# Expert stage: gate and up products ahead of the prior tile's down product, plain tile loops, results stored from ScalarE

**Trace summary.** One profiled execution on the slowest core, in us unless ns is written; L12 is line 12 of the kernel. 1 busy time (PEld: TensorE's weight loads), 2 busy tenths in 40 slices (PEclk: granted clock), 3 DMA queues, 4 the chain that ended last, 5 costly groups with the idle time before them and its releaser, 6 DMA issues.

```text
span 744.2 us, 9174 instructions
## 1 busy us (share of the span) xinstructions
PE 608.0 (82%) x3069; PEld 334.8 (45%) x3070; DVE 262.7 (35%) x574; ACT 110.3 (15%) x289; POOL 26.9 (4%) x29
## 2 busy tenths in 40 slices
PE   0758998898999999999993767999989967769940
PEld 0424554554555555555453334554544533435510
DVE  1300103785475564422364211323232311213226
ACT  2101112243222222000121000101001000001002
POOL 1000000000000000000000300000000000000027
PEclk9987999999999999999998698999999988989985
DMA  8999630003626252903939789999999999999325
GB/s 325 405 409 418 264 112 1 1 0 114 255 85 256 85 226 100 354 0 126 313 114 395 296 295 374 362 339 362 343 364 368 365 370 366 359 361 359 130 77 192
DMA packets 69551, 186.76 MB, mean 251 GB/s; under 512 B 6062, under 2 KB 6602, under 8 KB 66316
## 3 DMA queue, kind: packets, MB, share of 16 engines
q1 hardware_dynamic: 65804, 172.16, 64.3%
q10 hardware_dynamic: 1984, 7.86, 2.6%
q0 software_dynamic: 1728, 6.29, 2.3%
HBM read 168.30 MB, written 18.01 MB: 250 GB/s over the span
## 4 chain that ended last, share of the span: by engine, by line
PE 53%; SPq 21%; DMA 11%; issue 6%; DVE 4%; ACT 2%; POOL 2%; DVEq 1%; POOLq 0%; ACTq 0%
PE bank L817 11%; SPq L550 9%; PE bank L952 8%; PE bank L886 6%; SPq L434 4%; DMA big<-in_w_in 4%; PE bank L966 3%; DMA big<-in_w_mod 3%; PE bank L871 3%; PE bank L873 3%; DMA big<-in_w_exp_up 3%; PE bank L680 2%; PE bank L682 2%; PE bank L651 2%; PE bank L789 2%
## 5 line engine op out<-in xcount | busy, mean ns | idle before, releaser
L952 PE MATMUL bank<-big,work 128*64 128x256 f32 x1280 | 158.4, 410 | 34.7 <-DMA big<-in_w_exp_up 22.5
L952 PEld LDWEIGHTS bank<-big,work 128*64 128x64 f32 x1280 | 104.9, 149 | 94.3 <-issue 52.5
L817 PE MATMUL bank<-hT,big 128*128 128x384 f32 x256 | 87.0, 488 | 1.7 <-ACT big L1456 1.7
L966 PE MATMUL bank<-big,work 128*64 128x512 f32 x320 | 73.1, 598 | 13.0 <-ACT work L1529 13.0
L817 PEld LDWEIGHTS bank<-hT,big 128*128 128x128 f32 x256 | 47.7, 190 | 36.1 <-ACT big L1456 3.6
L1327 DVE COPY hT<-bank 128x512 f32<-128x512 f32 x20 | 13.8, 692 | 99.8 <-PE bank L966 99.8
L1317 DVE TENSOR_SCALAR work<-work 128x256 f32<-128x256 f32 x20 | 5.9, 294 | 115.2 <-ACT work L1526 115.2
L966 PEld LDWEIGHTS bank<-big,work 128*64 128x64 f32 x320 | 22.2, 136 | 51.0 <-issue 38.4
L886 PE MATMUL bank<-big 128*128 128x512 f32 x96 | 41.4, 592 | 0.0
L1165 DVE RECIPROCAL big<-big 128x384 f32<-128x384 f32 x16 | 40.8, 2553 | 1.2
L680 PE MATMUL bank<-big,hT 128*128 128x512 f32 x48 | 26.4, 634 | 13.9 <-DMA big<-in_w_in 11.8
(11 more groups left out here) (203 smaller groups left out, 606.6 us busy)
## 6 DMA issues: line engine op xcount, KB each, us to landing
big<-in_w_exp_gate SPq DMA_DIRECT2D x16, 2048.0 KB, 14.9
big<-in_w_exp_up SPq DMA_DIRECT2D x16, 2048.0 KB, 19.2
big<-in_w_exp_down SPq DMA_DIRECT2D x16, 2048.0 KB, 14.6
big<-in_w_mod SPq DMA_DIRECT2D x12, 2048.0 KB, 12.4
big<-in_w_in SPq DMA_DIRECT2D x4, 2048.0 KB, 17.7
slots<-yTt ACTq DMA_DIRECT2D x3, 2048.0 KB, 29.7
slots<-hT SPq DMA_DIRECT2D x40, 128.0 KB, 9.4
work<-slots SPq DMA_DIRECT2D x38, 128.0 KB
```

Of the source, the lines that this page charges most:

```text
L817: i = mm(bank[:, 0:NTOK], w[:, k, c0:c0 + P], hT[:, k, :], start=(k == 0), stop=(k == KC - 1))
L952: i = mm(B[4 * w][SLOTS * g:SLOTS * (g + 1), 0:256], xeT[:, k % 4, k // 4, :], wgu[:, w, k, g * 256:(g + 1) * 256], start=(k == 0), stop=( ...
L966: i = mm(B[1][SLOTS * g:SLOTS * (g + 1), :], actT[:, f % 2, f // 2, :], wdn[:, f, g * 512:(g + 1) * 512], start=(f == 0), stop=(f == 3))
```

**Old kernel.**

| what | number |
|---|---|
| time, median of 3 runs | 744.92 us (744.23 to 745.59) |
| span of the profiled execution | 744.2 us |
| mean granted TensorE clock in it | 0.936 |
| PE busy | 608.0 us (82%) |
| DVE, ACT, POOL busy | 262.7, 110.3, 26.9 us |
| gate and up products, L952 | 1280 matmuls, 158.4 us |
| down products, L966 | 320 matmuls, 73.1 us |
| PE idle before L966 | 13.0 us, ended by ACT's copy (L1529) |
| PE idle before L952 | 34.7 us, of it 22.5 us ended by the up weights |
| stores of results, from issue to landing | 40 of 128 KB, median 9.4 us |

**Computes.**

```python
def hier_moe(h, ...):
    ...
    a = jnp.einsum('nd,edf->nef', t, w_gate)      # d = 1024, f = 512, 16 experts, float32
    u = jnp.einsum('nd,edf->nef', t, w_up)
    act = jax.nn.silu(a) * u * combine.astype(t.dtype)[..., None]
    y = jnp.einsum('nef,efd->nd', act, w_down)
    return y.reshape(b, s, d)
```

**Patch.** PE computes a tile's gate product, the transposes of the prior tile's activations, then the tile's up product; the prior tile's down product follows after the next rows' transposes. DVE and ACT loop over all tiles without regard to experts. Results go through one buffer instead of four and are stored by ACT's DMA queue. SP waits for the last down product of an expert (`t_y`), no longer for its copied result, before it reloads the down weights; a third and later tile's rows are loaded when the rows before them are transposed. The semaphores of the stores become one (`d_rows`).

```diff
@@ SP @@
-            def store(T2, row, buf, done):
-
-                sp.wait_ge(t_ye, T2)
-                for g in range(2):
-                    sp.dma_start(slots[bass.ds(row, SLOTS), g * 512:(g + 1) * 512], ye[SLOTS * g:SLOTS * (g + 1), buf, :]).then_inc(done, 16)
...
-                with sp.If(tiles < 3):
-                    sp.wait_ge(t_u, last)
-                    refill()
-                results(e, s, first, tiles)
                 with sp.If(tiles > 2):
-                    refill()
+                    with sp.Fori(2, tiles) as j:
+                        row = rows(first + j)
+                        sp.wait_ge(t_xeTp, sp.snap(first + j))
+                        load_tile(row, s, 1, d_xmore)
+                sp.wait_ge(t_u, last)
+                load_rows(next_row, next_first, next_tiles, s)
+                load_gate(e + ESLOTS, s)
+                load_up(e + ESLOTS, s)
+                sp.wait_ge(t_y, last)
                 load_down(e + ESLOTS, s)
@@ PE @@
-            def tile(T1, s, weights_in, between):
+            def gate_up(T1, s, weights_in, prior=True):
...
+                pe.wait_ge(t_xeTs, T1)
+                pe.wait_ge(d_gu[s], weights_in)
+                if prior:
+                    pe.wait_ge(t_act, pe.snap(T1 - 1))
+                half(0).then_inc(t_g, 1)
+                if prior:
+                    act_T()
+                half(1).then_inc(t_u, 1)
+
+            def act_T():
+
                 for q in range(2):
                     i = tr(B[3][:, q * P:(q + 1) * P], actv[:, q * P:(q + 1) * P], ident)
                 i.then_inc(t_aTp, 1)
...
+            def down(after, s, weights_in):
+
+                wdn = piece(3 * s + 2).rearrange("p (k n) -> p k n", n=D)
+
+                pe.wait_ge(t_aTs, after)
+                pe.wait_ge(d_dn[s], weights_in)
+                pe.wait_ge(t_ye, after)
...
                 with pe.If(tiles > 1):
+                    rows_T(s, 1, (d_xg[s], n_xg))
+                if not last:
+                    with pe.If(tiles < 2):
+                        next_rows()
+                with pe.If(first > 0):
+                    down(pe.snap(first + 1), s_prior, n_prior)
+                with pe.If(tiles > 1):
+                    gate_up(pe.snap(first + 2), s, n_gu)
                     with pe.If(tiles > 2):
                         with pe.Fori(2, tiles) as j:
                             rows_T(s, 1, (d_xmore, pe.snap((more + j) * 32 - 32)))
+                            down(pe.snap(first + j), s, n_dn)
+                            gate_up(pe.snap(first + j + 1), s, n_gu)
+                    if not last:
+                        next_rows()
+                    down(pe.snap(first + tiles), s, n_dn)
+                if last:
+                    pe.wait_ge(t_act, pe.snap(first + tiles))
+                    act_T()
+                    down(pe.snap(first + tiles + 1), s, n_dn)
+                else:
+                    gate_up(pe.snap(first + tiles + 1), s_next, n_gu if s_next else times(n + 1, 32))
@@ DVE @@
-                v.wait_ge(*stored)
+
+            def results(T1):
+
                 v.wait_ge(t_y, T1)
-                cp(ye[:, buf, :], B[1][:, :]).then_inc(t_ye, 1)
+                v.wait_ge(d_rows, v.snap(T1 * 32 + 32) if not isinstance(T1, int) else T1 * 32 + 32)
+                cp(ye[:, 0, :], B[1][:, :]).then_inc(t_ye, 1)
...
+            with v.Fori(3, total + 1) as T1:
+                products(v.snap(T1 + 0))
+                results(v.snap(T1 - 1))
@@ ACT @@
+            def store(T1):
...
+                act.wait_ge(t_ye, act.snap(T1 + 2))
+                for g in range(2):
+                    act.dma_start(slots[bass.ds(row, SLOTS), g * 512:(g + 1) * 512], ye[SLOTS * g:SLOTS * (g + 1), 0, :]).then_inc(d_rows, 16)
...
+            with act.Fori(3, total + 1) as T1:
+                rows_T(act.snap(T1 + 0))
+                gate_exp_tile(act.snap(T1 + 0))
+                store(T1 - 2)
+                act_out(act.snap(T1 - 1))
```

More of the change, by code:

```diff
@@ L335, in program @@
         d_dn = [sem(f"d_dn{s}") for s in range(ESLOTS)]
-        d_scat, d_xmore, d_ymore = map(sem, ("d_scatter", "d_xg_more", "d_y_more"))
+        d_scat, d_xmore, d_rows = map(sem, ("d_scatter", "d_xg_more", "d_slot_rows"))
         d_xg = [sem(f"d_xg{s}") for s in range(ESLOTS)]
-        d_y0 = [sem(f"d_y_slot{s}") for s in range(ESLOTS)]
         d_gath = [sem(f"d_gather{t}") for t in range(NT)]
@@ L565, in expert, with more_rows @@
                 next_row, last = rows(next_first), sp.snap(first + tiles)
[L567 to L571, removed]
-                with sp.If(tiles < 3):
-                    sp.wait_ge(t_u, last)
-                    refill()
-                results(e, s, first, tiles)
-                with sp.If(tiles > 2):
-                    refill()
-                load_down(e + ESLOTS, s)
+                with sp.If(tiles > 2):
+                    with sp.Fori(2, tiles) as j:
[7 more added lines that the diff above has]
+                sp.wait_ge(t_y, last)
+                load_down(e + ESLOTS, s)
+            def more_rows(e, s):
+                first, tiles = routed(sp, e)
+                with sp.If(tiles > 2):
+                    with sp.Fori(2, tiles) as j:
+                        row = rows(first + j)
+                        sp.wait_ge(t_xeTp, sp.snap(first + j))
+                        load_tile(row, s, 1, d_xmore)
             with sp.Fori(0, (NE - ESLOTS) // ESLOTS) as g:
@@ L584, in _ @@
             expert(NE - ESLOTS - 1, (NE - ESLOTS - 1) % ESLOTS)
-            results(NE - 3, (NE - 3) % ESLOTS, *routed(sp, NE - 3))
+            more_rows(NE - 3, (NE - 3) % ESLOTS)
+            first, tiles = routed(sp, NE - 3)
+            sp.wait_ge(t_y, sp.snap(first + tiles))
             for r in range(2):
                 sp.dma_start(g5[:, r, :], modd[r:r + 1, 3 * D:4 * D].to_broadcast([P, D])).then_inc(d_g5, 16)
-            results(NE - 2, (NE - 2) % ESLOTS, *routed(sp, NE - 2))
-            results(NE - 1, (NE - 1) % ESLOTS, *routed(sp, NE - 1))
+            more_rows(NE - 2, (NE - 2) % ESLOTS)
+            more_rows(NE - 1, (NE - 1) % ESLOTS)
             for t in range(NT):
@@ L606, in _ @@
             pool.wait_ge(*V.at("slots"))
-            for s in range(ESLOTS):
-                pool.wait_ge(d_y0[s], 16)
-            pool.wait_ge(d_ymore, 16)
+            pool.wait_ge(d_rows, 4 * 16)
             for t in range(NT):
@@ L941, in _, with half @@
             pe.wait_ge(*V.at("tab"))
-            def tile(T1, s, weights_in, between):
+            def gate_up(T1, s, weights_in, prior=True):
                 wgu = big[:, 3 * s * PIECE:(3 * s + 2) * PIECE].rearrange("p (w k n) -> p w k n", w=2, k=KC)
[L945 to L949, removed]
+                def half(w):
                     for k in range(KC):
@@ L953, in tile @@
                                    start=(k == 0), stop=(k == KC - 1))
-                    i.then_inc(t_u if w else t_g, 1)
-                between()
-                pe.wait_ge(t_act, T1)
+                    return i
+                pe.wait_ge(t_xeTs, T1)
[7 more added lines that the diff above has]
+            def act_T():
                 for q in range(2):
@@ L959, in tile @@
                 i.then_inc(t_aTp, 1)
-                pe.wait_ge(t_aTs, T1)
-                pe.wait_ge(d_dn[s], weights_in[1])
-                pe.wait_ge(t_ye, T1)
+            def down(after, s, weights_in):
[3 more added lines that the diff above has]
+                pe.wait_ge(t_ye, after)
                 for f in range(4):
@@ L974, in expert, with next_rows @@
                 n_gu, n_dn, n_xg = times(n, 32), times(n, 16), times(n, 64)
[L975 to L994, removed]
-                with pe.If(tiles > 1):
-                    tile(pe.snap(first + 2), s, (n_gu, n_dn), after_second)
+                s_next, s_prior = (s + 1) % ESLOTS, (s - 1) % ESLOTS
+                n_prior = n_dn if s else times(n - 1, 16)
+                def next_rows():
+                    n_next = n_xg if s_next else times(n + 1, 64)
+                    rows_T(s_next, 0, (d_xg[s_next], n_next))
+                with pe.If(tiles > 1):
+                    rows_T(s, 1, (d_xg[s], n_xg))
[6 more added lines that the diff above has]
+                    gate_up(pe.snap(first + 2), s, n_gu)
                     with pe.If(tiles > 2):
@@ L999, in expert @@
                             rows_T(s, 1, (d_xmore, pe.snap((more + j) * 32 - 32)))
-                            tile(pe.snap(first + j + 1), s, (n_gu, n_dn), lambda: None)
-                        next_expert()
+                            down(pe.snap(first + j), s, n_dn)
[9 more added lines that the diff above has]
+                    gate_up(pe.snap(first + tiles + 1), s_next, n_gu if s_next else times(n + 1, 32))
+            gate_up(1, 0, 32, prior=False)
             with pe.Fori(0, NE // ESLOTS) as g:
@@ L1312, in _, with products @@
             v.drain().then_inc(t_ye, 1)
```

(48 more changed lines are left out.)

**Outcome.** The edit cost 3.8% of the run time.

The changed kernel took 775.16 us (772.37 to 777.4) beside 745.25 us (744.23 to 745.76) for the kernel before: ratio 1.038, 95% interval 1.0331 to 1.0429. It is slower by some 30 us where 742 us, a little faster, was forecast.

The account below looks back on a forecast made before the run. The prediction took the stream of weights to set the pace in the middle of the expert stage, and TensorE alone after 690 us. It summed 744.9 + 2 - 5 = 742 us, with 8 chances in 10 between 734 and 749 us.

Parts of the forecast that it names:

- the tail becomes some 2 us longer: End of the expert stage, after the last wait for weights: the tail of 50.4 us grows by some 2 us.
- the forecast's own case on the other side: Expert stage: nothing comes back from the stream; the tail's 2 us and a later reload make it 748 us.
- The down product that the new order puts behind the wait: Start of the tail: the prior tile's down product, 3.65 us plus about 0.44 us of transposes, goes into the tail.
- The last tile's chain: End of the tail: the last tile's own chain of work stays exposed; no size given.
- the stream gets a quarter to a third back, about 5 us: Weight stream: its dips cost 18 us over 13 experts; results moved to ACT's queue bring about 5 us back.
- The stream bounds the stage: Middle of the expert stage, until about 690 us: weights at some 360 GB/s set the pace, not TensorE.
- the 0.6 us wait of each tile: Ahead of each down product: removal gives nothing up to the tile at 665.02 us, about 2.4 us in four behind.
- The later reload of the down weights: Weight loads between experts: should not bind, as two experts' loads are in line.
- the single result buffer: Stores of the results: should not bind, as a store has a whole tile of 12 us to land.

**Why the prediction was wrong.**

**The main cause was outside the forecast: PE's program.** The forecast added two terms to the time before, 2 us more in the tail and 5 us back from the stream of weights. It took PE and that stream as the only two that can set the pace, and put the supply of PE's instructions at nothing without a reason: that is the step that failed. The change takes the first tile's gate and up products out of PE's loop over the experts and puts them ahead of it, which moves the loop's start by some 128 instructions. From there a round no longer stays on the engine: 30 packets of 16 KB of code were fetched between 480 and 690 us where the kernel before fetched none, and at three jumps from the loop's end back to its start PE waited 6.16, 7.29 and 6.82 us, which no engine and no data transfer ended. With 108 unused instructions ahead of the loop, and nothing else, the changed kernel took 754.75 us (beside 749.0 for the kernel before on the same chip) instead of 775.16 us (beside 745.25), with no fetch in that stretch; the same unused instructions ahead of the loop of the kernel before took that one from 749.0 to 793.38 us. So by these medians some 24 us of the 30 are code, and the rest is what the change does otherwise.

**Why the place matters, as far as the runs tell.** In the straight part of PE's program before the loop, a fetch starts every 259 instructions on the mean (2,333 recorded instructions over nine fetches, 125 to 352 each), so a 16 KB packet holds about 256. The round of three experts, 1716 instructions, is 1716 / 256 = 6.7 packets long. In the kernel before the loop starts 47 recorded instructions after such a fetch, 0.2 of a packet, so the round would end at 6.9 and touch seven; 128 instructions on it would end at 7.4 and touch eight. All six kernels fit seven as what stays and eight as what doesn't: a round shortened to 1211 instructions stays, one lengthened to 2106 by unused code doesn't, and the two kernels with unused code ahead of the loop change sides. For that the loop of the kernel before has to start 19 to 76 instructions behind a packet's border; the 47 lie in this range. The seven and the eight stay an estimate all the same, since a fetch need not start just at a border. Shown is that the place alone, with the round unchanged, turns the fetching on and off.

**Step "the tail becomes some 2 us longer": right in kind, too small.** With an expert's second and later tiles run through one loop body, the loop is short enough to be fetched no more, and the changed kernel shows what it does apart from code: 4.2 us slower (752.68 beside 748.51). That is close to the forecast's own case on the other side, in which nothing comes back from the stream (748 us, some 3 us slower). In the kernel before, 50.4 us lay between the first product that follows the last wait for weights and the end of the last down product. In the shortened loop it is 55.7 us (668.35 to 724.02; L938 is gate and up, L966 the down product, L954 the transposes of the activations, L1526 ACT's copy of them):

```profile
668.35 5.00 PE L938 MATMUL bank<-big,work 128*64 128x256 f32 x32 [6.96 <-issue]
...
712.44 3.60 PE L966 MATMUL bank<-big,work 128*64 128x512 f32 x16
715.98 0.44 PE L954 MATMUL bank<-con,work 128*128 128x128 f32 x2
718.67 5.35 PE L966 MATMUL bank<-big,work 128*64 128x512 f32 x16 [2.26 <-ACT work L1526]
```

The timeline of PE says why it is 5.3 us and not 2. The down product that the new order puts behind the wait was counted. The last tile's chain was named but given no price: ACT issues the store of the tile before ahead of its copy of the last transposes, so that PE waits 2.26 us. Not counted was that the last down product took 5.35 us where 3.65 us is usual: the granted clock was 0.68 on the mean from 718.6 to 724 us, so for a part of it at the lower of its two levels (1.2 of 2.4 GHz), after 2.6 us in which PE was almost idle. The order alone doesn't bring this, as the changed kernel's own last down product, after the same wait, took 3.65 us at a granted clock of 1.00.

**Step "the stream gets a quarter to a third back, about 5 us": wrong.** The stores of the results left the weights' queue for ACT's, and that was to make up part of the dips in the stream's rate. With the stores moved and no code fetched, in the shortened loop, the stream moves 360 GB/s between 480 and 690 us, as it did before the change, and its rate falls once per expert as it did. Three stretches of 2 us of the shortened loop (the last two columns are DMA share and GB/s):

```profile
530.00:532.00 2.00, 2.00 (x20) 1.20 (x18) 0.14 (x1) 0.39 (x1) 0.00 (x0) 1.00 1.03 407
534.00:536.00 2.00, 2.00 (x20) 1.16 (x18) 0.84 (x2) 0.00 (x0) 0.00 (x0) 1.00 1.08 255
538.00:540.00 2.00, 2.00 (x14) 0.86 (x12) 0.31 (x1) 0.00 (x0) 0.00 (x0) 1.00 1.09 286
```

So moving the stores to another queue gives no measurable rate. What makes the dip was not taken apart; the gathered rows, which kept their queue, were not tried.

**Steps that held.** The stream bounds the stage: wherever no code is fetched, taking away the 0.6 us wait of each tile gives nothing before the tail (the last wait for weights ends at 665.02 us in the kernel before and at 668.35 us in the shortened loop). The later reload of the down weights doesn't bind there, nor does the single result buffer: in the shortened loop both are as in the changed kernel, the DMA share is 1.05 from 480 to 690 us, and PE shows no wait ahead of a down product.

**What to carry to other kernels.**

A loop that PE runs without fetching its code again has a length and a place, and a change that touches only the code ahead of it can push it over the edge: look at the rows of the instruction queues in a stretch where the loop should be warm, before and after. Waits put down to "issue" at the jump back to a loop's start, together with code packets in steady state, mean that the program is being fetched; the waits alone don't, since the shortened loop had 19.8 us of them ahead of its gate products without a packet. Fold the rare branches into one body, so that the round has room to spare, before the order of the work is tuned.

**What the runs showed of the hardware.**

- Code costs far more than its bytes: the 30 packets between 480 and 690 us were 0.49 MB of the 71.65 MB moved there, and of the 30 us that the changed kernel lost some 24 went when the fetches did.
- In the kernel before, code that is never run cost 64 us inside the loop and 44 us ahead of it.
- The number of packets doesn't give the loss: with 30, 30 and 29 of them in that stretch the changed kernel and the kernel before with unused code inside and ahead of its loop lost 30, 64 and 44 us. What a jump back to the loop's start costs differs: 6 to 7 us with one packet in the changed kernel, 13 to 15 us with three in the kernel before with unused code ahead of its loop. Why the one needs three packets there and the other one was not taken apart.
- The stall spreads: while PE waits for code it frees no weight slot, and the stream runs dry (share 0.86 between 480 and 690 us with the unused code in the loop, 1.05 in the kernel before).
